# A recurrence without its mask, a first token tile in three column groups, and decay sums in one product

### Which function is being tuned?

```python
def hybrid_layer(x, mem_k, mem_v, lru_h, lru_conv, gla_s, ssd_h, ssd_conv, W):
    h = rmsnorm(x, W['norm_mix'])
    u = h @ W['w_in']
    ...
def rg_lru_branch(x_in, gate_in, h0, conv_buf, conv_w, conv_b, wa, ba, wx, bx, lam):
    xc, new_buf = causal_conv(x_in, conv_buf, conv_w, conv_b)
    r, i = ...            # sigmoid gates of xc
    a = jnp.exp(log_a)    # log_a from r and lam
    u = jnp.sqrt(-jnp.expm1(2.0 * log_a)) * (i * xc)
    a_cum, h_from_zero = lax.associative_scan(_lru_combine, (a, u), axis=1)
    h = a_cum * h0[:, None] + h_from_zero       # h[t] = a[t] * h[t-1] + u[t]
    ...
def ssd_chunked(x, dt, a, bm, cm, h0):
        cum = jnp.cumsum(dai, axis=1)                    # dai = dt * a
        seg = cum[:, :, None] - cum[:, None, :]
        decay = jnp.exp(jnp.where(mask, seg, -jnp.inf))
        ...
```

### What does the change do?

Three parts. (1) The recurrence: the zeroing of the masked columns of `u` on GpSimd between two VectorE steps goes. Instead GpSimd, once the factors `a` are there, multiplies one column of `a` in each block of 128 by a flag (`pmr`, now 8 columns), and sets to zero the one ahead of the samples; VectorE copies the samples' start itself. `r_gate(2)`, `r_tanh(3)` and the copy of `k0` move forward in their engines' lists. (2) Token tile 0 is loaded, split and multiplied in three groups of 344 columns; the squares get a third buffer. (3) The samples' decay sums: VectorE spreads and masks the 16 heads' steps, and one product replaces 16.

```diff
-    "pmr": (P, PRE),
+    "pmr": (P, DT),
-        SQP = KEA[:, PRE:PRE + 2 * T].rearrange("p (i n) -> p i n", i=2)
+        SQP = [KEA[:, PRE:PRE + T], KEA[:, PRE + T:PRE + 2 * T], XR[:, 0:T]]
...  (SyncE)
-            sp.dma_start(raw(0)[:, 0:DT // 2], first_w[:, 0:DT // 2]).then_inc(S("first_half_in"), 16)
-            load_x(0)
+            for g, (c0, n) in enumerate(GROUPS):
+                sp.dma_start(hX[:, 0, c0:c0 + n], I["xP"][:, 0, c0:c0 + n]).then_inc(first_x[g], 16)
+                if g == 0:
+                    sp.dma_start(raw(0)[:, 0:DT // 2], first_w[:, 0:DT // 2]).then_inc(S("first_half_in"), 16)
...  (GpSimd)
-                pool.wait_ge(S("u_raw"), t + 1)
-                U, A = LRU_U[t % 2], LRU_A[t % 2]
-                link(pool.memset(U[:, LP:XS0], 0.0))
-                pool.tensor_copy(U[:, XS0 - 1:XS0], PV[:, t, V_H0:V_H0 + 1])
-                pool.memset(A[:, LP:XS0], 0.0)
-                link(pool.tensor_tensor(U[:, 0:PRE], U[:, 0:PRE], PMR, MUL))
-                pool.sem_inc(S("u"), 1)
+                pool.wait_ge(S("a2"), t + 1)
+                A = LRU_A[t % 2]
+                starts = A[:, 0:LP:P]
+                link(pool.tensor_tensor(starts, starts, PMR, MUL))
+                link(pool.memset(A[:, XS0 - 1:XS0], 0.0))
+                pool.sem_inc(S("a_set"), 1)
...  (TensorE)
-                pe.wait_ge(S("h_lo"), k + 1)
+                if k:
+                    pe.wait_ge(S("h_lo"), k + 3)
...
+                        if k == 0 and name == "lx0":
+                            pe.wait_ge(S("h_lo"), g + 1)
...
-                for h in range(SH):
-                    da = DTT[0:LS, 1, PT + 1, h:h + 1].broadcast_to([LS, LS])
-                    mm = pe.matmul(bank("sgs")[0:LS, h * LS:(h + 1) * LS], da, m_le[0:LS, 0:LS], start=True, stop=True)
-                done(mm, "sgs")
+                pe.wait_ge(S("segs"), 1)
+                done(pe.matmul(bank("sgs")[0:LS, 0:SH * LS], ones[0:LS, 0:LS], RMS.rearrange("p h i -> p (h i)"),
+                               start=True, stop=True), "sgs")
...  (ScalarE: tile 0 in groups; the weight's first half between group 0 and group 1)
+            for g, (c0, n) in enumerate(GROUPS):
+                cols = slice(c0, c0 + n)
+                act.wait_ge(first_x[g], 16)
+                act_to(Hh[:, 0, cols], hX[:, 0, cols], ACT.Copy, scale=PV[:, 0, V_NMIX:V_NMIX + 1]).then_inc(S("h_hi"), 1)
+                if g == 2:
+                    act_to(hO[:, 0], hX[:, 0, PRE:T], ACT.Copy, scale=PV[:, 0, V_NMIX:V_NMIX + 1])
+                act_to(SQP[0][:, cols], hX[:, 0, cols], ACT.Square).then_inc(S("sq0"), 1)
+                if g == 0:
+                    act.wait_ge(S("first_half_in"), 16)
+                    act_to(hi_of("lx0")[:, 0:DT // 2], raw(0)[:, 0:DT // 2], ACT.Copy).then_inc(S("first_hi"), 1)
...  (in lru_gates, last tile, ahead of the wait for uvar)
+                    r_tanh(3)
+                    copy_out("k0", QK[:, 1, 0:2])
...
-            copy_out("k0", QK[:, 1, 0:2])
...
-            r_tanh(3)
...  (VectorE)
+            def tokens_lo(k, cols, count):
+                dve.wait_ge(S("h_hi"), count)
+                dve.wait_ge(S("sq0"), count)
+                stt(Hl[:, k, cols], hX[:, k, cols], PV[:, k, V_NMIX:V_NMIX + 1], Hh[:, k, cols].bitcast(F32), MUL, SUB).then_inc(
+                    S("h_lo"), 1)
+            for g, (c0, n) in enumerate(GROUPS):
+                tokens_lo(0, slice(c0, c0 + n), g + 1)
+                if g == 0:
+                    dve.wait_ge(S("first_hi"), 1)
+                    tt(lo_of("lx0")[:, 0:DT // 2], ...).then_inc(S("first_lo"), 1)
...  (in lru_scan)
+                if t == DT - 1:
+                    r_gate(2)
                 dve.wait_ge(S("a2"), t + 1)
...
                 if t == DT - 1:
                     for i in range(2):
                         make_lo(f"k0.{i}")
-                    r_gate(2)
                 dve.wait_ge(S("umul"), t + 1)
                 link(tt(U[:, 0:XCW], U[:, 0:XCW], T1[:, 0:XCW], MUL))
-                dve.sem_inc(S("u_raw"), 1)
+                link(dve.tensor_copy(U[:, XS0 - 1:XS0], PV[:, t, V_H0:V_H0 + 1]))
...
-                dve.wait_ge(S("u"), t + 1)
+                dve.wait_ge(S("a_set"), t + 1)
                 link(dve.tensor_tensor_scan(T1[:, 0:XCW], A[:, 0:XCW], U[:, 0:XCW], 0.0, MUL, ADD))
...
+                if n == 3:
+                    dve.wait_ge(S("gla_out"), 32)
+                    da = DTT[0:LS, 1, PT + 1].unsqueeze(2).broadcast_to([LS, SH, LS])
+                    tt(RMS, da, mid(m_le[0:LS, 0:LS], SH), MUL).then_inc(S("segs"), 1)
```

More of the change, by code:

```diff
@@ L251 @@
     "wlow": (P, DT, 48), "walpha": (RANK + 1, GH * DK), "wax": (P, DT, P), "pv": (P, DT, NV),
-    "pq": (P, CT, NQ), "gn": (P, 2), "tm": (P, 2, SH), "pmt": (P, PT + 2), "pmr": (P, PRE),
+    "pq": (P, CT, NQ), "gn": (P, 2), "tm": (P, 2, SH), "pmt": (P, PT + 2), "pmr": (P, DT),
     "s_gla": (P, GH, DV), "s_ssd": (P, 512), "memT": (P, DT, M), "kts": (P, DT, M), "vs": (P, 2, D)}
@@ L332, in build_program @@
         lb = [L[:, i * LBUF:(i + 1) * LBUF] for i in range(7)]
-        PMR = KEA[:, 0:PRE]
+        PMR = KEA[:, 0:DT]
         WLOW = KEA[:, PRE + 2 * T:PRE + 2 * T + DT * 48]
-        SQP = KEA[:, PRE:PRE + 2 * T].rearrange("p (i n) -> p i n", i=2)
+        SQP = [KEA[:, PRE:PRE + T], KEA[:, PRE + T:PRE + 2 * T], XR[:, 0:T]]
         WAX = GA[:, 0:D].rearrange("p (t m) -> p t m", t=DT)
@@ L419, in build_program @@
         w_in = [S(f"w_in{i}") for i in range(SLOTS)]
+        first_x = [S("xp_in0"), S("first_x1"), S("first_x2")]
         def bank(name):
@@ L1219, in _ @@
             act_to(ST[:, 0:1], ST[:, 0:1], ACT.Copy)
-            act.wait_ge(S("first_half_in"), 16)
-            act_to(hi_of("lx0")[:, 0:DT // 2], raw(0)[:, 0:DT // 2], ACT.Copy).then_inc(S("first_hi"), 1)
             act.wait_ge(S("pv_in"), 16)
-            for k in range(DT):
[L1224 to L1229, removed]
+            for g, (c0, n) in enumerate(GROUPS):
[8 more added lines that the diff above has]
+                    act_to(hi_of("lx0")[:, 0:DT // 2], raw(0)[:, 0:DT // 2], ACT.Copy).then_inc(S("first_hi"), 1)
+            for k in range(DT):
+                if k:
+                    act.wait_ge(S(f"xp_in{k}"), 16)
+                    act_to(Hh[:, k], hX[:, k], ACT.Copy, scale=PV[:, k, V_NMIX:V_NMIX + 1]).then_inc(S("h_hi"), 1)
+                    act_to(hO[:, k], hX[:, k, PRE:T], ACT.Copy, scale=PV[:, k, V_NMIX:V_NMIX + 1])
+                    if k >= 3:
+                        act.wait_ge(S("sq0_used"), max(k - 3, 1))
+                    act_to(SQP[k % 3], hX[:, k], ACT.Square).then_inc(S("sq0"), 1)
                 if k == 0:
@@ L1530, in _ @@
                     freed(act_to(TOT[:].rearrange("p s h -> p (s h)"), bank("tot")[:, 0:2 * SH], ACT.Exp), "tot")
-                    act.wait_ge(S("segs"), 1)
+                    act.wait_ge(S("segs"), 2)
                     act_to(RMS, RMS, ACT.Exp).then_inc(S("segs_exp"), 1)
@@ L1659, in make_lo @@
                 tt(lo_of(name), raw(UAT[name]), hi_of(name).bitcast(F32), SUB).then_inc(S("w_lo"), 1)
-            dve.wait_ge(S("first_hi"), 1)
-            tt(lo_of("lx0")[:, 0:DT // 2], raw(0)[:, 0:DT // 2], hi_of("lx0")[:, 0:DT // 2].bitcast(F32), SUB).then_inc(
-                S("first_lo"), 1)
+            def tokens_lo(k, cols, count):
[7 more added lines that the diff above has]
+                    dve.wait_ge(S("first_hi"), 1)
+                    tt(lo_of("lx0")[:, 0:DT // 2], raw(0)[:, 0:DT // 2], hi_of("lx0")[:, 0:DT // 2].bitcast(F32), SUB).then_inc(
+                        S("first_lo"), 1)
             for k in range(DT):
-                dve.wait_ge(S("h_hi"), k + 1)
-                dve.wait_ge(S("sq0"), k + 1)
-                stt(Hl[:, k], hX[:, k], PV[:, k, V_NMIX:V_NMIX + 1], Hh[:, k].bitcast(F32), MUL, SUB).then_inc(S("h_lo"), 1)
+                if k:
+                    tokens_lo(k, slice(0, T), k + 3)
                 if k == 2:
@@ L1672, in _ @@
                 if k:
-                    link(tt(SQ0, SQP[:, 0] if k == 1 else SQ0, SQP[:, k % 2], ADD))
+                    link(tt(SQ0, SQP[0] if k == 1 else SQ0, SQP[k % 3], ADD))
                     dve.sem_inc(S("sq0_used"), 1)
@@ L2279 @@
             xT=np.ascontiguousarray(x.reshape(PT, P, DT, P).transpose(1, 2, 0, 3).reshape(P, DT, PRE)),
-            pmt=pmt, pmr=np.ascontiguousarray(np.broadcast_to(real[None], (P, PRE))),
+            pmt=pmt, pmr=np.ascontiguousarray(np.broadcast_to((np.arange(DT) != NCORES - 1 - c).astype(np.float32)[None], (P, DT))),
             s_gla=np.ascontiguousarray(i["state_gla_S"][0, c].transpose(1, 0, 2)),
```

### What does the profiler show before the change?

One profiled execution on the slowest core, in us unless ns is written; L12 is line 12 of the kernel. 1 busy time (PEld: TensorE's weight loads), 2 busy tenths in 40 slices (PEclk: granted clock), 3 DMA queues, 4 the chain that ended last, 5 costly groups with the idle time before them and its releaser, 6 DMA issues.

```text
span 833.0 us, 16101 instructions; the slowest of 8 cores (828.3 to 833.0 us)
## 1 busy us (share of the span) xinstructions
PE 806.9 (97%) x5806; PEld 753.2 (90%) x5806; DVE 385.6 (46%) x649; ACT 297.6 (36%) x540; POOL 29.9 (4%) x60
## 2 busy tenths in 40 slices
PE   3999999999989999999999999999999999999996
PEld 3899999999868988899899999999689989999996
DVE  3885576665464164201357666787352121222111
ACT  6746876866984142112323122222030121100100
POOL 1001101111110000000000000000100000000000
PEclk9999999999989999999999999999999999999999
DMA  8824543234401335224432324334978837888884
GB/s 232 264 76 153 153 139 106 90 112 139 164 27 63 106 124 149 92 102 155 150 114 78 127 77 127 103 114 136 304 247 264 267 102 252 267 278 291 285 272 145
DMA packets 39520, 134.16 MB, mean 161 GB/s; under 512 B 6177, under 2 KB 7201, under 8 KB 38802
## 3 DMA queue, kind: packets, MB, share of 16 engines
q1 hardware_dynamic: 35378, 119.20, 45.1%
q0 software_dynamic: 1520, 8.42, 3.1%
q10 hardware_dynamic: 2544, 5.51, 2.1%
HBM read 127.77 MB, written 5.34 MB: 160 GB/s over the span
## 4 chain that ended last, share of the span: by engine, by line
PE 92%; DMA 3%; ACT 2%; issue 2%; DVE 1%; POOL 0%; DVEq 0%; SPq 0%; ACTq 0%; POOLq 0%
PE PS L643 34%; PE PS L629 22%; PE PS L1172 5%; PE PS L766 5%; PE PS L807 5%; PE PS L688 3%; PE PS L669 3%; DMA W<-wch 2%; PE PS L620 2%; PE PS L719 2%; PE PS L828 2%; PE PS L1131 1%; DMA hX<-xP 1%; PE PS L895 1%; PE PS L775 1%
## 5 line engine op out<-in xcount | busy, mean ns | idle before, releaser
L629 PE MATMUL PS<-Hh,Wh 128*128 128x344 f32 x392 | 126.9, 324 | 0.0
L643 PEld LDWEIGHTS PS<-hO,W 128*128 128x128 f32 x1024 | 121.6, 190 | 4.6 <-issue 3.7
L629 PE MATMUL PS<-Hh,Wl 128*128 128x344 f32 x392 | 125.2, 319 | 0.0
L629 PE MATMUL PS<-Hl,Wh 128*128 128x344 f32 x392 | 125.2, 319 | 0.0
L643 PE MATMUL PS<-hO,W 128*128 128x136 f32 x1024 | 124.4, 280 | 0.0
L643 PE MATMUL PS<-L,W 128*128 128x136 f32 x832 | 97.7, 279 | 0.3 <-DVEq L2134 0.3
L643 PEld LDWEIGHTS PS<-L,W 128*128 128x128 f32 x832 | 96.9, 190 | 0.7 <-issue 0.7
L629 PEld LDWEIGHTS PS<-Hh,Wh 128*128 128x128 f32 x392 | 73.6, 188 | 0.7 <-issue 0.7
L629 PEld LDWEIGHTS PS<-Hl,Wh 128*128 128x128 f32 x392 | 73.7, 188 | 0.0
L629 PEld LDWEIGHTS PS<-Hh,Wl 128*128 128x128 f32 x392 | 73.7, 188 | 0.0
L1188 ACT ACTIVATE L<-PS 128x336 f32<-128x336 f32 (+3 forms) x96 | 31.9, 367 | 57.4 <-PE PS L777 24.4
(11 more groups left out here) (345 smaller groups left out, 1313.1 us busy)
## 6 DMA issues: line engine op xcount, KB each, us to landing
W<-wch SPq DMA_DIRECT2D x211, 512.0 KB, 5.0
hX<-xP SPq DMA_DIRECT2D x8, 516.0 KB, 11.5
XR<-xT ACTq DMA_DIRECT2D x5, 448.0 KB, 4.3
L<-xT ACTq DMA_DIRECT2D x3, 448.0 KB, 3.5
GA<-memT SPq DMA_DIRECT2D x2, 512.0 KB, 18.6
m_scr<-GA POOLq DMA_DIRECT2D x1, 1024.0 KB, 5.8
L<-vs POOLq DMA_DIRECT2D x1, 1024.0 KB, 14.5
HA<-kts POOLq DMA_DIRECT2D x1, 1024.0 KB, 18.2
```

Source lines behind the costliest of these rows:

```text
L629: mm = pe.matmul(bank(f"{name}:{g}")[0:m, 0:n], A[:, k], X[:, k, c0:c0 + n], start=k + p == 0, stop=k == DT - 1 and p == 2)
L643: mm = pe.matmul(bank(job)[:, i * n:(i + 1) * n], raw(u)[:, k], X[:, k], start=k == 0, stop=k == DT - 1)
```

### How fast was the old version?

| what | before |
|---|---|
| time, median of 3 runs | 833.61 us (832.74 to 833.64) |
| profiled execution, its own time | 834.49 us |
| its span, slowest core (core 3) | 833.0 us |
| spans of the eight cores | 828.3 to 833.0 us |
| PE busy | 806.9 us, 97% |
| DVE, ACT, POOL busy | 385.6, 297.6, 29.9 us |
| share of PE in the chain that ended last | 92% |

### What was expected?

TensorE, busy in 97% of the span, was taken to bound the kernel, so only its pauses counted. Terms 2.0 + 3.2 + 1.2 + 0.7 = 7.1 gave 826.5 us, taken as 827.0; range 823.5 to 831.0.

### Did it help?

The edit saved 0.64% of the run time.

The changed kernel takes 828.5 us in the profiled execution and 827.57 us in another one, against 833.15 us before (median of five). The ratio is 0.9936, 95% interval 0.9916 to 0.9956: 833.15 x 0.0064 = 5.3 us less.

A forecast was written before the change was run, and what follows sets the result against it.

The forecast's parts named there:

- The first tile: First stage, token tile 0 in column groups: TensorE starts near 8.3, stage ends near 36.3 instead of 38.38; 2.0 us gained.
- the forecast's chain: First stage: the last split on VectorE ends at 33.71, then the last tile's 18 products take about 3.2 us.
- the way to end slower: First stage: column groups leave TensorE gaps, four more tiles at slow spacing, stage ends 8 us later; 836.5 us, chance 0.04.
- The third square buffer: First stage, splits on VectorE: it lets them run perhaps 0.6 us earlier.
- the base of 38.38: End of the first stage before the change, taken as 12.89 + 25.49 = 38.38 us.
- The end of the recurrence: Last scan without GpSimd's mask, r_gate(2) ahead: the product begun at 245.82 begins near 242.5, held by ScalarE's gate logarithms; 3.2 us.
- The pace behind the pause: Product after TensorE's wait: its 24 products took 5.34 us, later ones 2.84; a shorter pause returns half the loss, 1.2 us.
- The decay sums: Decay sums: 32 passes in 0.88 us become a few; 0.7 us gained.

### Why the prediction came out as it did

The kernel became faster by 5.3 us, 833.15 to some 828 us; forecast were 6.6 us, 827.0. The main cause is the end of the recurrence: GpSimd's mask no longer stands between the last product and the scan, and so TensorE gets the keys' products sooner. With the recurrence's part and the decay sums alone, and the first tile whole, the kernel took 828.35 us, ratio 0.9948 with an interval of 0.9930 to 0.9965: all of the gain that the runs can tell.

1. **The first tile was mis-sized: 2.0 us forecast, 0.5 measured in the mean of the cores.** The step that failed: the last split on VectorE sets where the first stage ends, so it ends near 36.3. It does so only if TensorE keeps up. TensorE started at 7.3 to 8.2 us, near the 8.3 forecast, but then had nothing to do before the second token tile (tile 1) was split, for 0.8 to 2.9 us. On the worst core products came every 0.287 us, not every 0.157, from the first one until 21.9, and the stage ended at 38.66; on core 4 they came at 0.157 right after a pause of 1.25, and it ended at 35.81. With 36 idle products ahead of the first tile and in its pauses, the stage ended at 36.29 in the mean, and on every core 3.05 to 3.07 us after its last split: the forecast's chain was right for a TensorE at full pace. The forecast had named this loss as the way to end slower, at 8 us and four tiles; here it was up to 2.0 on a core (5.06 from the last split to the end in place of 3.06), over the second tile and the start of the third.

   Two more terms were off. The third square buffer was to bring the splits 0.6 forward: in the three kernels that have it the last split ends at 32.97 to 33.23 in the mean, in four of the five that have two buffers at 33.05 to 33.10, so that nothing of it shows (the fifth, the kernel before, has 33.54). And the base of 38.38 was read on the slowest core, which by the start of the next products ended the stage at 38.22, while the eight cores ended it at 37.30 in the mean; so 2.0 was more than most cores could gain. Even the 0.5 is near the spread: five profiles of kernels with the first tile whole lie at 36.68 to 37.30 in the mean, the two with groups and no idle products at 36.52 and 36.81.

2. **The end of the recurrence was right in kind and near in size, with another holder.** Forecast: the second of the keys' products, which had waited 2.8 us for VectorE, begins 3.2 us sooner (its own figures, 245.82 and 242.5, give 3.3), and then the gate logarithms on ScalarE hold it. Measured from the stage end it begins 207.55 - 204.69 = 2.9 us sooner. What holds it is still VectorE's own list (core 1): scan, the last gate `r_gate(3)` from 241.95, then the first subtraction of logarithms from 242.30, one after another, while ScalarE's first logarithm was done by 239.7. Taken apart: with the mask alone taken out, the stretch from the stage end to the products behind the keys is 3.9 us shorter; with only the order changed it is 0.1 shorter, since TensorE's two waits just become one of 3.6; with both it is 5.2 shorter. Here a wait that was taken away ahead of a longer one was worth next to nothing until the longer one went.

3. **The pace behind the pause: 1.2 us counted back, 1.2 measured**, from the second keys' product to the products behind the keys (57.28 to 56.05 in the mean). The forecast took it as half of the loss on each core; it comes as all or little per core: that product takes 3.1 on four cores and about 4.6 on the other four. That the mean agrees is luck: in the run with idle products on TensorE, with the same wait of 1.1, it is slow on two cores only. With the wait at 0.7, in the kernels that have the new recurrence and the first tile whole, it takes 3.1 on all eight.

4. **The decay sums: 0.7 forecast, 0.6 measured** (0.88 to 0.31).

5. **The parts don't add.** With the groups on top of the new recurrence a pause in VectorE's list is 0.98 in place of 0.61, the wait ahead of the second keys' product 1.1 in place of 0.7, and the stretch 260.75 in place of 259.65. That takes back more than the groups bring at the start. Why that pause is longer isn't settled: it is 0.61 with the groups alone and with the recurrence alone, and 0.96 to 0.98 only in the kernels with both, on every core. No run changed it by itself. That the kernel without the groups is still no faster (828.35 us) comes in the main from the part behind the keys: in its profile the granted clock falls to 0.50 for 3.4 us near 481 us on five cores, which take 1.8 us longer there than the other three, and in the changed kernel's profile on none. What sets that isn't known either.

The four terms as measured give 0.5 + 2.9 + 1.2 + 0.6 = 5.2 of the 5.3. The profiled spans fell by 6.2 in the mean of the cores. Of the last 1 us some 0.4, an estimate, is such a fall of the clock near 487 us, which two cores of the kernel before show: they took 1.6 us longer behind the keys than the other six. The rest wasn't traced to a cause.

Of the two paces: the trace has 0.287 us between products of 344 columns at the start and after a pause, 0.157 later. On core 5 of the changed kernel the granted clock is 0.50 while they are 0.287 apart, so the slow spacing is the lower level of 1.2 GHz. The Trainium skill, page "TensorE: Matmul & The Clock Gate", section "Back-to-back issue gap", gives the spacing of isolated products as the columns divided by the clock, at the upper level with 2.5 ns added; for 344 columns that is an estimate of 0.287 us at 1.2 GHz and of 0.146 at 2.4 GHz. The trace agrees at the lower level; at the upper level its 0.157 differs and decides here.

### What carries over to other kernels?

A head start for the engine that bounds the kernel is worth only what its feed can sustain: find the last piece of the feed, and ask whether the bounding engine still runs at full pace when that piece comes: here four cores with pauses of 1.9 to 2.9 us ran at half pace for 3 to 6 us behind them. Where two waits stand in line, price each of them with the other gone: here the shorter was worth 0.1 us alone and 1.3 after the longer had gone. And take the base from all cores, not from the slowest one, when a term differs by 2 us between cores, and from more than one profile: the mean of the cores still differed by 0.6 us between kernels with the same first tile.

### What did the runs show of the hardware that wasn't expected?

- The same pause has different effects on different cores: in the changed kernel TensorE ran two products over 17 rows for 1.1 us and then waited 1.1 ahead of the second keys' product; four cores took 3.1 us for it and four about 4.6. After waits of 0.7 all eight took 3.1. Before, waits of 1.3 to 2.9 left all eight at 4.3 to 5.5.
- Ahead of the second token tile, in the two kernels with groups and no idle products, the granted clock fell to 0.50 in or soon after seven of the eight pauses of 1.9 to 2.9 us (on the eighth core it hadn't risen yet), and after none of the eight pauses of 0.6 to 1.5 (on three of these cores it hadn't risen yet).
- At the start the clock column can mislead. Below are views by windows (us, busy time and count of PE, PEld, DVE, ACT and POOL, PEclk, DMA share, GB/s). In the changed kernel, while products were 0.287 apart, core 5 reads 0.50:

```profile
15.60:21.60 6.00, 6.00 (x21) 5.23 (x22) 5.28 (x6) 6.00 (x9) 0.00 (x0) 0.50 0.98 315
```

  Core 1 reads 1.00 at the same spacing, as the trace's record of its clock only begins at 22.13 us, where the pace rises; at the later keys' product the column shows the slow pace there too:

```profile
16.00:21.90 5.90, 5.83 (x20) 5.05 (x21) 5.18 (x5) 5.90 (x10) 0.00 (x0) 1.00 0.98 326
...
243.30:248.00 4.70, 4.65 (x25) 4.55 (x26) 3.46 (x5) 4.02 (x7) 0.00 (x0) 0.64 0.00 0
```

  Ahead of the first record it is the spacing of the products, not the clock column, that tells the pace.
- GpSimd's product over 8 columns, one in each block of 128, took 1.27 us, that over 896 took 2.1: a hundredth of the work in more than half of the time. It comes early enough now that VectorE never waits for it.
